# Attention over eight groups of 128 queries, taken in the order 0, 7, 1, 6, 2, 5, 3, 4

## The chip, the core and the metric

The kernel runs on one core of a Trainium2 chip. The metric is the device time of one execution in microseconds (us); lower is better. The core has five engines that run their own instruction lists and wait for each other by semaphores: TensorE (PE, with PEld for its weight loads), VectorE (DVE), ScalarE (ACT), GpSimd (POOL) and SyncE (SP, which only issues DMAs here).

## The reference

One layer of a decoder step over a prompt of 1024 tokens and 8 decode tokens. The part that matters is the prompt's attention: 8 heads of 64, in 2 key heads (kv) of 4 query heads each, over three branches.

```python
def one_block(i):                       # i = 0..7, 128 queries each
    q0 = i * Q_BLOCK
    qb = lax.dynamic_slice_in_dim(q, q0, Q_BLOCK, axis=1)
    ...
    kw = lax.dynamic_slice_in_dim(kv_w_pad, q0, WINDOW + Q_BLOCK, axis=1)
    ...
    return nsa_attend(qb, q_pos, kv_c, kv_s, kw, w_pos, gb)
o = lax.map(one_block, jnp.arange(s // Q_BLOCK))
# nsa_attend: three masked softmaxes per head, weighted by gates and added
return gates[..., 0:1] * o_c + gates[..., 1:2] * o_s + gates[..., 2:3] * o_w
```

The compressed branch (o_c) sees 16 block summaries, the window branch (o_w) the last 512 keys, the selected branch (o_s) all keys up to the query, since 16 blocks of 64 are all there are. Group i therefore has i+1 blocks of 128 keys in the selected branch and min(i, 4)+1 in the window branch. No group depends on another.

## The kernel before

The program is a row of stages with a barrier of all engines between them: norm and projection, pooling, **prompt attention** (the stage of the change), decode attention, merge, MLP. Attention's outputs overwrite the query tile qT in place, each group its own columns.

**Units and blocks.** `units` (L975) lists 32 units (i, kv, br), in the order in which they are worked: for each group i, kv 0 window, kv 0 selected, kv 1 window, kv 1 selected. "Window" (br 0) holds the window keys and the 16 compressed ones. A unit is cut into blocks of up to 128 keys by `key_blocks` (L984): a window unit of group i has min(i, 4)+2 blocks (2 to 6), a selected one i+1 (1 to 8). `blocks` is the flat list of all 148.

**One unit's way through the engines**, for four heads k: PE makes scores (`scores`, L1107, two PSUM buffers in turn), DVE the row maximum and bias (L1276 to L1282), ACT the exponentials into `prob` with their sums (L1185), DVE the softmax share for a pair of heads (`shares`, L1294 to L1296), POOL multiplies prob by share (L1257; in groups 5 to 7 DVE takes one head of each pair of a selected unit, L1300). Then, block by block, PE transposes prob into `pT` (`turn`, L1141), ACT cuts p_hi (L1196), DVE cuts p_lo (L1306), and PE multiplies by the values (`values`, L1153 and L1154).

**The pipeline is one unit deep.** While PE goes through the blocks of unit n, it also issues the four score jobs of unit n+1. `jobs_at(t)` (L997) says which: in a unit of one to three blocks all four (with four or five, the first two) in front of the first transpose, in a longer one a job per block. DVE makes the shares of unit n+1 after it has cut a block: those of a pair whose second job ran in the block before, or, in the unit's last block, in that block. The first transpose of unit n+1 waits until all four heads are scaled.

**Fill.** 192 fill steps of six matmuls each (`fill`, L1077: the merge gates, which are independent of attention) are dealt out over the blocks by a due time made of the block counts, with more for short units (L1012 to L1023). Each gate weight needs a hi cut on ACT (L884) and a lo cut on POOL (L889); the lo cut stands in POOL's list behind the scaling of the unit after the one that holds its step. SP writes each gate sum to DRAM and loads the next weight.

**Next group's queries.** `cut_q` on ACT (L1198, the copy L1202) and DVE (L1309, L1313 and L1314) cuts the next group's queries, behind the last score job of the group, so in the blocks of the window unit of kv 1. It also fixes which columns of qT come next.

Of the kernel before, what the change touches and what calls it, by code (L numbers as in the profile page):

```python
# [27 lines left out]
NB = TP // P  # L28
NCH = 3
CH = T // NCH  # L30
HEADS, KVH, GRP, HD = 8, 2, 4, 64
# [212 lines left out]
def hybrid_step(nc, x_prompt, x_sample, cache_cmp_kv, cache_sel_kv, state_win_kv, state_pool, page_table,  # L244
# [3 lines left out]
    with ExitStack() as root:  # L248
# [380 lines left out]
        def rows_of(kv):  # L629
            return slice(kv * HD, (kv + 1) * HD)  # L630
# [341 lines left out]

        SEL, WIN, CMP = 0, TP, TP + WINDOW + P
        NKP = CMP + NCB
        units = [(i, kv, br) for i in range(NB) for kv in range(KVH) for br in range(2)]  # L975
        NUN = len(units)
        PAIRS = GRP // 2
        RING = 2
# [49 lines left out]
        def gates_of(xs):  # L1028

            return [x // 4 for x in xs if x % 4 == 3]  # L1030
# [5 lines left out]
        with ExitStack() as st:  # L1036
# [18 lines left out]
            qhi_ready, qlo_ready, scores_done, bias_ready, exp_done = (sem(n) for n in ("qhi_ready", "qlo_ready", "scores_done", "bias_ready", "exp_done"))  # L1055
# [6 lines left out]
            with nc.Block() as block:  # L1062
# [13 lines left out]
                def _(pe):  # L1076
# [19 lines left out]
                    def branch(ps, s, kv, g, k0, k1, masks):  # L1096

                        for c in range(k0, k1, 512):
                            e = min(c + 512, k1)
                            inside = [(at, m) for at, m in masks if c <= at < e]  # L1100
                            last = product(ps[:, c - k0:e - k0], kv, g, k_st[:, kv, s, c:e], True, bool(inside))
                            for z, (at_key, m) in enumerate(inside):
                                last = pe.matmul(ps[:, at_key - k0:at_key - k0 + P], identb[:], m[:], start=False,
                                                 stop=(z == len(inside) - 1), skip_group_check=True)
                        return last

                    def scores(n, k):  # L1107
                        i, kv, sel = units[n]
                        job = n * GRP + k
                        ps = sps[job % 2]  # L1110
                        if k == 0 and kv == 0 and not sel:
                            pe.wait_ge(qlo_ready, i + 1)
                        if job >= 2:
                            pe.wait_ge(exp_done, job - 1)
                        if sel:
                            last = branch(ps, 0, kv, k, 0, (i + 1) * P, [(i * P, causal)])
                        else:
                            first = max(0, i - WB) * P
                            branch(ps, 1, kv, k, first, (i + 1) * P, [(i * P, causal)] + ([(first, behind)] if i >= WB else []))
                            whole = i < WB  # L1120
                            c0 = WINDOW + P
                            product(ps[:, c0:c0 + NCB], kv, k, kc_st[:, kv], whole, True)
                            last = pe.matmul(ps[:, c0:c0 + NCB], identb[:], cmask[:, i], start=False, stop=True,
                                             skip_group_check=True)
                        last.then_inc(scores_done, 1)
# [47 lines left out]
                @block.scalar  # L1173
                def _(act):
                    def exps(n, k):
                        i, _, sel = units[n]
                        job = n * GRP + k
                        ps, par = sps[job % 2], n // 2 % 2
                        if k == 0 and n >= 2:
                            act.wait_ge(pT_done, blocks_before[n - 1])  # L1180
                        act.wait_ge(bias_ready, job + 1)
                        nw = (min(i, WB) + 1) * P
                        todo = [(1, 0, (i + 1) * P, SEL)] if sel else [(2, 0, nw, WIN), (0, WINDOW + P, NCB, CMP)]
                        for which, c0, m, to in todo:
                            last = act.activation(prob[:, k, to:to + m], ps[:, c0:c0 + m], ACT.Exp, scale=SCALE,  # L1185
                                                  bias=bias[:, par, k, which:which + 1],
                                                  accum_out=total[:, par, k, which:which + 1])
                        last.then_inc(exp_done, 1)

                    def cut(t):  # L1190
                        n, z = blocks[t]
                        m = key_blocks(n)[z][3]
                        act.wait_ge(pT_done, t + 1)
                        if t >= RING:
                            act.wait_ge(pv_done, t - RING + 1)
                        act.activation(p_hi[0:m, t % RING], pT[t % RING][0:m, :], ACT.Copy).then_inc(phi_ready, 1)  # L1196

                    def cut_q(i):  # L1198
                        if i:
                            act.wait_ge(scores_done, GRP * 2 * KVH * i)  # L1200
                        for kv in range(KVH):
                            act.activation(qd[rows_of(kv), kv], qT[rows_of(kv), :, i * P:(i + 1) * P], ACT.Copy).then_inc(qhi_ready, 1)  # L1202

                    def take(q):

                        act.wait_ge(pv_done, blocks_before[2 * q + 2])
                        act.activation(half[:], out[HD:P], ACT.Copy).then_inc(half_ready, 1)

                    def gate(m):

                        act.wait_ge(gate_done, m + 1)
                        if m >= 2:
                            act.wait_ge(sum_out[m % 2], 16 * (m // 2))
                        act.activation(gsum[:, m % 2], gps[:, 0:CH], ACT.Copy).then_inc(sum_ready, 1)  # L1214

                    cut_q(0)
                    for k in range(GRP):
                        exps(0, k)
                        for m in gates_of(range(k * FIRST // GRP, (k + 1) * FIRST // GRP)):
                            gate(m)  # L1220
                    for t in range(NBL):
                        jobs = jobs_at(t)
                        for z, (n, k) in enumerate(jobs):
                            if z + 1 < len(jobs):
                                exps(n, k)
                            for m in gates_of(steps_after(t, z)):
                                gate(m)
                        cut(t)
                        for n, k in jobs[-1:]:
                            exps(n, k)  # L1230
                            i, kv, sel = units[n]
                            if k == GRP - 1 and kv == KVH - 1 and sel and i + 1 < NB:
                                cut_q(i + 1)
                        for m in gates_of(steps_after(t, len(jobs))):
                            gate(m)
                        if t - 1 in ends:
                            take(ends[t - 1])
                        for u in gate_cuts_at(t):
                            cut_gate_hi(act, u)
                    take(NUN // 2 - 1)  # L1240
# [26 lines left out]
                def _(dve):  # L1267
# [38 lines left out]
                        dve.tensor_tensor(p_lo[0:m, t % RING], pT[t % RING][0:m, :], p_hi[0:m, t % RING].bitcast(F32), ALU.subtract)\  # L1306
                           .then_inc(plo_ready, 1)

                    def cut_q(i):  # L1309
                        dve.wait_ge(qhi_ready, KVH * (i + 1))  # L1310
                        for kv in range(KVH):
                            own, other = rows_of(kv), rows_of(1 - kv)
                            dve.tensor_copy(qd[other, kv], qd[own, kv].bitcast(F32))  # L1313
                            last = dve.tensor_tensor(ql[own, kv], qT[own, :, i * P:(i + 1) * P], qd[own, kv].bitcast(F32), ALU.subtract)  # L1314
                        last.then_inc(qlo_ready, 1)
# [15 lines left out]
                    for t in range(NBL):  # L1331
                        for n, k in jobs_at(t):
                            maxima(n, k)
                        cut(t)
                        if t - 1 in ends:
                            take(ends[t - 1])
                        ready = jobs_at(t - 1) if t and not last_block(t - 1) else []
                        for n, k in ready + (jobs_at(t) if last_block(t) else []):
                            if k % 2:
                                shares(n, k // 2)  # L1340
                        for n, k in jobs_at(t):
                            i, kv, sel = units[n]
                            if k == GRP - 1 and kv == KVH - 1 and sel and i + 1 < NB:
                                cut_q(i + 1)
                    take(NUN // 2 - 1)

        sem.recycle()
# [1086 lines left out]
```

## Time and profile before

| what | value |
|---|---|
| median of three runs | 2073.7 us (2067.61 to 2076.02) |
| profiled execution | 2078.76 us, of which the span from first to last instruction is 2077.0 us |
| granted TensorE clock, mean | 0.933 of full speed |
| PE busy | 1806.8 us, 87% of the span |
| attention stage | 435.8 to 970.3 us |

Busy PE counts matmuls, at either clock; a matmul's time in the trace is longer when the clock is granted at half. In the timeline view a bracket at the end of a line gives the idle time of that engine just before the line, and what ended it.

### The profile page before, as it was taken

What the parts mean: (1) busy time and instruction counts of PE and PEld (TensorE: products, weight loads), DVE (VectorE), ACT (ScalarE), POOL (GpSimd) and SP (SyncE); (2) the same over time, 40 slices, a digit from 0 to 9 for tenths busy, and PEclk for the clock granted to TensorE, in tenths of its full rate; (3) what the DMA queues carried; (4) which work ended last, traced back from release to release, by engine and by line L of the source; (5) the groups of instructions that cost most, each with busy time, mean ns of one, the idle gap of its engine ahead of it and who ended that gap; (6) DMA issues with size and microseconds to landing.
All of it is one profiled execution on the core that took longest, in us unless ns stands there. A gap on an engine that the chain in (4) does not pass through costs nothing. (4 is left out here: it accounts for less than half of the span.)

```text
span 2077.0 us, 26057 instructions
## 1 busy us (share of the span) xinstructions
PE 1806.8 (87%) x10834; PEld 1640.5 (79%) x10834; DVE 759.6 (37%) x1381; ACT 555.9 (27%) x1042; POOL 606.7 (29%) x457
## 2 busy tenths in 40 slices
PE   6899995678889888896799786599999999999996
PEld 2788874467777776774699776599999999999996
DVE  2311114244456555663334468721121112111246
ACT  3200001024445544552224123321022012102312
POOL 1211101014445543441024147322112111211332
PEclk9899997988989998998699998799999999999998
DMA  8343325301110100002254002121111111111412
GB/s 265 82 119 95 98 66 162 88 24 42 45 35 28 35 24 21 21 28 79 84 168 137 32 31 71 32 61 41 51 46 47 48 45 51 42 51 41 132 47 67
DMA packets 210486, 139.24 MB, mean 67 GB/s; under 512 B 53317, under 2 KB 206065, under 8 KB 210329
## 3 DMA queue, kind: packets, MB, share of 16 engines
q1 hardware_dynamic: 195611, 124.14, 20.9%
q10 hardware_dynamic: 14758, 13.44, 2.0%
q8 instruction: 86, 1.41, 0.3%
q14 instruction: 31, 0.25, 0.0%
HBM read 117.95 MB, written 21.92 MB: 67 GB/s over the span
## 5 line engine op out<-in xcount | busy, mean ns | idle before, releaser
L1257 POOL TENSOR_SCALAR prob<-prob,share 128x16 f32<-128x16 f32 (+8 forms) x180 | 198.7, 1122 | 290.0 <-DVE share L1296 290.0
L1971 POOL TENSOR_TENSOR ff_lo<-ff_raw,ff_hi 128x1024 fp32r<-128x1024 f32 x56 | 137.0, 2449 | 481.3 <-ACT ff_hi L1792 481.3
L1087 PE MATMUL gate_ps<-h_hi,gate_w_hi 128*128 128x344 f32 x384 | 144.6, 377 | 17.7 <-ACT gate_sum L1214 10.6
L172 POOL TENSOR_TENSOR w_lo<-w_raw,w_hi 128x512 fp32r<-128x512 f32 (+1 forms) x31 | 55.7, 1801 | 331.3 <-ACT w_hi L168 241.2
L2110 PE MATMUL ff_acc<-h_hi,ff_hi 128*128 128x344 f32 x672 | 142.7, 321 | 0.6 <-DVE relu_c L2257 0.6
L2110 PE MATMUL ff_acc<-h_lo,ff_hi 128*128 128x344 f32 x672 | 142.7, 321 | 0.0
L2110 PE MATMUL ff_acc<-h_hi,ff_lo 128*128 128x344 f32 x672 | 141.9, 320 | 0.0
L1306 DVE TENSOR_TENSOR p_lo<-pT,p_hi 128x512 fp32r<-128x512 f32 (+1 forms) x148 | 101.8, 688 | 106.9 <-ACT p_hi L1196 106.3
L1185 ACT ACTIVATE prob<-scores,bias 128x640 f32<-128x640 f32 (+7 forms) x192 | 105.8, 556 | 96.8 <-DVE bias L1282 58.0
L1196 ACT ACTIVATE p_hi<-pT 128x512 fp32r<-128x512 f32 (+1 forms) x148 | 88.2, 596 | 159.2 <-PE pT L1141 158.4
L1087 PE MATMUL gate_ps<-h_lo,gate_w_hi 128*128 128x344 f32 x384 | 128.6, 335 | 0.0
L1087 PE MATMUL gate_ps<-h_hi,gate_w_lo 128*128 128x344 f32 x384 | 128.5, 335 | 0.0
L1141 PE MATMUL pT<-ident,prob 128*128 128x128 f32 (+1 forms) x592 | 96.9, 289 | 34.1 <-POOL prob L1257 34.1
L2110 PE MATMUL ff_acc<-f_hi,ff_hi 128*128 128x344 f32 x576 | 122.5, 321 | 1.8 <-issue 1.8
L2110 PE MATMUL ff_acc<-f_lo,ff_hi 128*128 128x344 f32 x576 | 122.3, 321 | 0.0
L2110 PE MATMUL ff_acc<-f_hi,ff_lo 128*128 128x344 f32 x576 | 121.7, 320 | 0.0
L1792 ACT ACTIVATE ff_hi<-ff_raw 128x1024 fp32r<-128x1024 f32 x56 | 58.7, 1051 | 217.8 <-DMA ff_raw<-in_w_ff_dram 217.8
L2110 PEld LDWEIGHTS ff_acc<-h_lo,ff_hi 128*128 128x128 f32 x672 | 113.8, 189 | 0.0
L2110 PEld LDWEIGHTS ff_acc<-h_hi,ff_hi 128*128 128x128 f32 x672 | 113.1, 188 | 0.8 <-issue 0.8
L2110 PEld LDWEIGHTS ff_acc<-h_hi,ff_lo 128*128 128x128 f32 x672 | 112.0, 188 | 0.0
L1141 PEld LDWEIGHTS pT<-ident,prob 128*128 128x128 f32 (+1 forms) x592 | 69.3, 142 | 52.7 <-POOL prob L1257 37.3
L2339 DVE TENSOR_SCALAR relu<-ff_acc 128x1032 f32<-128x1032 f32 x28 | 34.5, 1233 | 200.1 <-PE ff_acc L2110 200.1
(368 smaller groups left out, 4087.1 us busy)
## 6 DMA issues: line engine op xcount, KB each, us to landing
ff_raw<-in_w_ff_dram SPq DMA_DIRECT2D x56, 512.0 KB, 4.0
wa_rest<-in_w_ada_dram SPq DMA_DIRECT2D x16, 1024.0 KB, 5.3
gate_spill<-gate_sum SPq DMA_DIRECT2D x48, 172.0 KB, 1.9
gates<-gate_spill SPq DMA_DIRECT2D x16, 516.0 KB, 4.8
wa<-in_w_ada_dram SPq DMA_DIRECT2D x8, 1024.0 KB, 9.8
gate_w_raw<-in_w_in_dram SPq DMA_DIRECT2D x16, 512.0 KB, 4.1
w_raw<-in_w_in_dram SPq DMA_DIRECT2D x30, 256.0 KB, 6.3
xt<-in_x_prompt_dram ACTq DMA_DIRECT2D x4, 1024.0 KB, 9.3
```

The source lines that it names most:

```text
L172: pool.tensor_tensor(self.w.lo[:, s, 0:k], self.w.raw[:, s, 0:k], self.w.hi[:, s, 0:k].bitcast(F32), ALU.subtract).then_inc(self.lo_ready, 1)
L1087: last = pe.matmul(gps[:, 0:CH], a[:, u % 2, k], h[:, k, c * CH:(c + 1) * CH], start=(k == 0 and n == 0), stop=(k == KD - 1 and n == 2))
L1141: last = pe.transpose(pT[t % RING][0:m, g * P:(g + 1) * P], prob[:, g, c:c + m], ident[:])
L1185: last = act.activation(prob[:, k, to:to + m], ps[:, c0:c0 + m], ACT.Exp, scale=SCALE, bias=bias[:, par, k, which:which + 1], accum_out=to ...
L1196: act.activation(p_hi[0:m, t % RING], pT[t % RING][0:m, :], ACT.Copy).then_inc(phi_ready, 1)
L1257: last = pool.tensor_scalar(y, y, share[:, n // 2 % 2, g, which:which + 1], None, ALU.mult)
L1306: dve.tensor_tensor(p_lo[0:m, t % RING], pT[t % RING][0:m, :], p_hi[0:m, t % RING].bitcast(F32), ALU.subtract)\
L1792: act.activation(hi, raw, ACT.Copy).then_inc(wfhi_ready, 1)
L1971: pool.tensor_tensor(lo, raw, hi.bitcast(F32), ALU.subtract).then_inc(wflo_ready, 1)
L2110: last = pe.matmul(accs[s][:, c, 0:CH], w[:, z % SLOTS, k], x[:, k, c * CH:(c + 1) * CH], start=(k == 0 and n == 0), stop=(k == KD - 1 and ...
L2339: dve.tensor_scalar(by_chunk(relu[:]), out(m % 2), 0.0, None, ALU.max).then_inc(ff_taken[m % 2], 1)
```

## The change

The groups are worked in the order 0, 7, 1, 6, 2, 5, 3, 4. Each group keeps its four units one behind the other. All lists (blocks, fill steps, jobs, ends) are made from `units` and follow; where the code used i as a running number it now uses the group's place in the order.

```diff
-        units = [(i, kv, br) for i in range(NB) for kv in range(KVH) for br in range(2)]
+        GROUPS = (0, 7, 1, 6, 2, 5, 3, 4)
+        units = [(i, kv, br) for i in GROUPS for kv in range(KVH) for br in range(2)]
@@
-                            pe.wait_ge(qlo_ready, i + 1)
+                            pe.wait_ge(qlo_ready, GROUPS.index(i) + 1)
@@ cut_q on ACT
-                    def cut_q(i):
-                        if i:
-                            act.wait_ge(scores_done, GRP * 2 * KVH * i)
+                    def cut_q(r):
+                        i = GROUPS[r]
+                        if r:
+                            act.wait_ge(scores_done, GRP * 2 * KVH * r)
@@ its call, on ACT and on DVE
-                            if k == GRP - 1 and kv == KVH - 1 and sel and i + 1 < NB:
-                                cut_q(i + 1)
+                            r = GROUPS.index(i) + 1
+                            if k == GRP - 1 and kv == KVH - 1 and sel and r < NB:
+                                cut_q(r)
@@ cut_q on DVE
-                    def cut_q(i):
-                        dve.wait_ge(qhi_ready, KVH * (i + 1))
+                    def cut_q(r):
+                        i = GROUPS[r]
+                        dve.wait_ge(qhi_ready, KVH * (r + 1))
```

## Rows read from the trace of the kernel before

**Rows 1.** The attention stage, windows view: us, busy by engine, PEclk, DMA share, GB/s.

```profile
435.80:970.30 534.50, 465.49 (x2776) 391.07 (x2776) 287.08 (x716) 249.38 (x624) 231.33 (x194) 0.93 0.11 30
```

**Rows 2.** What PE waited for in the stage, waits view: us, times, longest.

```profile
PE pT L1141 <- POOL prob L1257: 34.1, 21, 3.5
...
PE attn_out L1153 <- DVE p_lo L1306: 7.9, 5, 2.6
```

**Rows 3.** POOL's instructions by shape, lines view: busy, mean ns, idle before.

```profile
L1257 POOL TENSOR_SCALAR prob<-prob,share 128x640 f32<-128x640 f32 x40 | 75.3, 1884 | 84.7 <-DVE share L1296 84.7
...
L1257 POOL TENSOR_SCALAR prob<-prob,share 128x512 f32<-128x512 f32 x16 | 24.9, 1565 | 33.7 <-DVE share L1296 33.7
L1257 POOL TENSOR_SCALAR prob<-prob,share 128x16 f32<-128x16 f32 x64 | 20.9, 327 | 0.0
```

**Rows 4.** From group 1 to 2, timeline: start, us, engine, what, idle before.

```profile
550.32 0.66 PE L1141 MATMUL pT<-ident,prob 128*128 128x128 f32 x4
...
552.92 6.10 POOL L1257 TENSOR_SCALAR prob<-prob,share 128x384 f32<-128x384 f32 x8 [6.52 <-DVE share L1296]
...
554.96 0.33 PE L1093 MATMUL scores<-k_st,qd 128*128 128x384 f32 x1
...
559.08 0.66 PE L1141 MATMUL pT<-ident,prob 128*128 128x128 f32 x4 [2.04 <-POOL prob L1257]
```

**Rows 5.** From group 0 to 1, timeline.

```profile
490.60 0.60 PE L1141 MATMUL pT<-ident,prob 128*128 128x128 f32 x4
...
493.14 4.81 POOL L1257 TENSOR_SCALAR prob<-prob,share 128x256 f32<-128x256 f32 x8 [9.09 <-DVE share L1296]
...
493.67 0.39 PE L1093 MATMUL scores<-k_st,qd 128*128 128x256 f32 x1
...
495.61 0.39 PE L1093 MATMUL scores<-k_st,qd 128*128 128x256 f32 x1 [1.00 <-ACT prob L1185]
...
500.31 0.66 PE L1087 MATMUL gate_ps<-h_hi,gate_w_hi 128*128 128x344 f32 x1 [4.06 <-POOL gate_w_lo L889]
```

**Rows 6.** From group 3 to 4, timeline.

```profile
673.12 8.66 POOL L1257 TENSOR_SCALAR prob<-prob,share 128x640 f32<-128x640 f32 x8 [6.01 <-DVE share L1296]
...
681.83 1.11 PE L1141 MATMUL pT<-ident,prob 128*128 128x128 f32 x4 [3.54 <-POOL prob L1257]
```

**Rows 7.** Within group 7, timeline: a selected unit's scores, then the gate's lo cut.

```profile
931.74 0.39 PE L1093 MATMUL scores<-k_st,qd 128*128 128x512 f32 x1
...
932.65 0.23 PE L1103 MATMUL scores<-causal,identb 128*128 128x128 bf16 x1
...
936.37 0.66 PE L1087 MATMUL gate_ps<-h_hi,gate_w_hi 128*128 128x344 f32 x1 [1.65 <-POOL gate_w_lo L889]
```

**Rows 8.** From group 2 to 3, 4 to 5, 5 to 6, 6 to 7, timeline.

```profile
618.74 1.02 PE L1141 MATMUL pT<-ident,prob 128*128 128x128 f32 x4 [1.86 <-POOL prob L1257]
...
749.17 1.12 PE L1141 MATMUL pT<-ident,prob 128*128 128x128 f32 x4 [3.34 <-POOL prob L1257]
...
823.56 1.05 PE L1141 MATMUL pT<-ident,prob 128*128 128x128 f32 x4 [3.23 <-POOL prob L1257]
...
897.01 0.66 PE L1141 MATMUL pT<-ident,prob 128*128 128x128 f32 x4 [0.32 <-POOL prob L1257]
```

**Rows 9.** The query cut in groups 4 and 6, and PE behind it, timeline.

```profile
728.68 0.51 PE L1153 MATMUL attn_out<-p_hi,v_st 128*128 128x512 f32 x1 [1.35 <-DVE p_lo L1306]
...
874.64 0.61 PE L1153 MATMUL attn_out<-p_hi,v_st 128*128 128x512 f32 x1 [2.61 <-DVE p_lo L1306]
```

**Rows 10.** The stretches behind gaps on PE, windows view, columns as in rows 1.

```profile
500.30:511.00 10.70, 10.70 (x53) 9.90 (x54) 4.25 (x12) 4.05 (x8) 1.98 (x3) 0.72 0.05 18
...
559.10:570.00 10.90, 10.81 (x71) 9.14 (x71) 5.96 (x16) 6.28 (x14) 4.12 (x4) 1.00 0.07 24
...
749.20:757.00 7.80, 7.80 (x42) 6.80 (x43) 4.99 (x10) 5.05 (x9) 2.24 (x1) 0.82 0.01 2
...
874.60:884.00 9.40, 8.75 (x38) 6.54 (x39) 5.78 (x10) 2.27 (x7) 5.35 (x2) 0.64 0.05 19
```

More of the change, by code:

```diff
@@ L1342, in _ @@
                             i, kv, sel = units[n]
-                            if k == GRP - 1 and kv == KVH - 1 and sel and i + 1 < NB:
-                                cut_q(i + 1)
+                            r = GROUPS.index(i) + 1
+                            if k == GRP - 1 and kv == KVH - 1 and sel and r < NB:
+                                cut_q(r)
                     take(NUN // 2 - 1)
```

## The prediction

> **What bounds the kernel now.** The stage first, then what PE waits for in it, then one boundary between two groups at a time. The windows view of the attention stage gives 534.5 us, with PE busy in 465.5 of them at a granted clock of 0.93 [rows 1]. So PE is nearly the bound, and what an order of units can move is the 69 us of idle PE and the low clock: 0.07 x 534.5 = 37 us of full-rate time are not granted. Stages end in a barrier, and the one behind reads attention's outputs, so a microsecond here is a microsecond of the end.
>
> The waits view says that the largest idle item is the transpose of a unit's first block waiting for POOL's scaling: 34.1 us in 21 waits, none over 3.5; PE waiting for p_lo adds 7.9 [rows 2]. The chain behind the first: a unit's four heads must be scaled before its first transpose, and POOL is slow at it: 1884 ns for 640 keys, 1565 for 512, plus 327 for the compressed 16 [rows 3]; four heads of a wide window take 8.66 us in one run [rows 6], of 384 keys 6.10 [rows 4], of 256 keys 4.81 [rows 5]. The chain's cover is what PE has left to do after the shares: the rest of the current unit, and the score jobs that stand ahead of the next transpose.
>
> **What doesn't move.** Units, blocks, matmuls and bytes are the same, the four units of a group stay together, and SP's 48 stores and gate loads hang on the fill steps, whose number per unit comes out as before to within one (4 to 8 in each). So work inside a group costs nothing new. The seven places where one group hands over to the next move, and with them the query cut, the gate cuts and the clock. POOL's scaling and DVE's maxima are the same instructions.
>
> **The seven hand-overs.** The wait at one is max(0, chain of the next window - cover of the current selected unit). In the old order both grow together: narrow windows behind short units, wide ones behind long units. Idle PE at the seven, in order: 1.00 + 4.06 [rows 5], 2.04 [rows 4], 1.86 [rows 8], 3.54 [rows 6], 3.34, 3.23 and 0.32 [rows 8], together 19.4 us. The new ones:
>
> 0 to 7. One block, then a window of 640. In the old trace the block's transposes start at 490.60 and POOL starts 2.54 us later [rows 5]. With 8.66 us of scaling [rows 6] the next transpose can start at 490.60 + 11.2. PE's own work by then: the next unit's first score job started 3.07 us after the transposes, at 493.67 [rows 5], and is now one of 1024 keys, 1.1 us (931.74 to 932.88 [rows 7]): 4.2. Gap 7.0. Behind that transpose comes the fill step that needs gate weight 3, whose lo cut POOL runs after the scaling: 1.65 us for the same pair of places in group 7 [rows 7]. Together 8.6, so +3.5 against 5.06.
>
> 1 to 6. Two blocks, then 640. POOL starts at 552.92 as in the old hand-over from 1 to 2 and ends 8.66 later, 561.6 [rows 4, 6]; PE's own work ends at 554.96 plus one score job of 896 keys, estimated at 1.0 from the 1.1 for 1024 [rows 4, 7]: 556.0. Gap 5.6, +3.5 against 2.04.
>
> 2 to 5. Three blocks, then 640 in place of 512: 4 x (1884 - 1565) = 1.3 us more chain [rows 3], and one score job ahead of the transpose instead of two, some 0.4 less cover (estimated from the same job). 1.86 + 1.7 = 3.5, +1.7. That hand-over ran partly at the low clock, which stretched PE's cover; at full clock the gap could be 5.0, the upper end.
>
> 5 to 3. Six blocks, then 512 in place of 640. The second pair of heads ends it: 2 x 0.32 = 0.6 less [rows 3]: 2.6 against 3.23, -0.6.
>
> 3 to 4 is unchanged (3.54). 4 to 5 is gone: group 4 is last, with nothing to wait for, -3.34. 7 to 1 and 6 to 2: eight and seven blocks cover a 640 window but for 0.32 [rows 8], and the windows now are 256 and 384, so 0: -0.3.
>
> Sum: 3.5 + 3.5 + 1.7 - 0.6 - 3.34 - 0.3 = +4.4 us. The long units' spare cover goes to windows that need little, the short units meet the wide ones.
>
> **The query cut.** Seven before and after. It holds ACT and DVE in the window unit of kv 1 and delays p_lo, so PE idles 1.35 us in group 4 and 2.61 in group 6 [rows 9]. The last group has none: this was 7, now it is 4. Its work is the same for every group; what differs is how much wide exponentials crowd it. Taking group 6's row for group 7: -1.35 + 2.6 = +1.2 (ends 0 and 2.6).
>
> **Gate cuts.** The 1.65 us of rows 7 goes, since in group 7 the step that needs a fresh gate weight now stands in the unit's second block. In the second window unit of group 1 such a step stands among the score jobs, like the 4.06 of rows 5; there PE has one more fill step behind the shares and no wider scaling. I take +1.65, so 0 (ends -1.65 and +4).
>
> **The clock.** After the gap at 500 PE got 0.72 for 10.7 us, after the one at 749 0.82 for 7.8, after the one at 872 0.64 for 9.4, and after 2.04 us at 557 it stayed at 1.00 [rows 10]. Clock not granted is full-rate work put off: 0.28 x 10.7 = 3.0, 0.18 x 7.8 = 1.4, 0.36 x 9.4 = 3.4, mean 2.6, and 0 behind the shortest. The new order has long gaps at 1 to 6 and 2 to 5 and behind group 7's query cut, and loses the one at 4 to 5; the low clock around groups 2 and 3 was there already with a gap of 1.86, and group 7 had low clock of its own. I count one more such stretch net, +2.4 (ends -3.4 and +10.2: one fewer at the highest row, or three more).
>
> *The Trainium skill, "TensorE: Matmul & The Clock Gate", section "HAM oscillation — how this bites in real kernels", says that an idle gap of PE makes the gate fall back, so that the matmuls behind the gap run cold as well. Three of the four stretches in rows 10 agree, the fourth doesn't; by the rule alone each of the three longer gaps would be paid a second time, and the sum would be near that of rival 1.*
>
> **Sum.** 4.4 + 1.2 + 0 + 2.4 = +8.0 us. The profiled execution took 2078.76 us, of it 2077.0 span, 0.24% above the median of the three runs (2073.7), so it would become some 2087 with a span of 2085. For the timed runs I add the same to the median: 2081.7, **2082 us**, 0.4% slower, which is still within 0.5% (10.4 us), about what a measurement of this kernel can tell from no change.
>
> **Rivals.**
>
> 1. *The longer gaps are paid twice.* All three new gaps drop the clock at the dearest row, 3 x 3.4 = 10.2, with only 1.4 back for 4 to 5, and 2 to 5 runs at full clock (+1.5): 4.4 + 1.5 + 1.2 + 10.2 - 1.4 = +15.9, **2090 us, slower**. It decides from two net further stretches at the dear price (4.4 + 1.2 + 6.8 = 12.4). For it: rows 10, and 7.0 us would be twice the longest wait of rows 2 for POOL. Against: each hand-over already has low clock near it, and a stretch at half clock stretches the cover, so gap and clock partly replace each other. Chance 0.33.
>
> 2. *The waiting only changes place.* During a long gap ACT, DVE and POOL catch up with score jobs issued before it, and waits inside the wide group (PE for POOL, 34.1 us in 21 waits [rows 2], most of them inside a group) shrink by what the hand-over lost: 0 in all, **2074 us**, which is also what it would be if the clock gave back 8 us. Against: only one score job of the next unit is issued before such a gap. Chance 0.17, within 0.5%.
>
> 3. *Wide scaling starts early.* If behind a short unit the first pair of heads were scaled as soon as its two exponentials are done, POOL would start half a scaling (4.3 us) earlier at 0 to 7, 1 to 6 and 2 to 5: 4.4 - 13 = -8.6, and the clock would gain one or two stretches at 2.6: some -13, **2061 us, faster**. Against: the shares stand in DVE's list behind the cut of a block that PE transposes after all four score jobs, and POOL ran all eight multiplications in one piece in rows 4 to 6. Chance 0.05.
>
> **How the numbers follow.** The forecast (2076 to 2084) 0.45, rival 1 0.33, rival 2 0.17, rival 3 0.05. Within 0.5%: 0.45 + 0.17 = 0.62; slower 0.33; faster 0.05. The range takes in rivals 1 and 2 and the open ends: the query cut and the gate at their low ends with a full low stretch fewer give 4.4 - 1.65 - 3.4 = -0.7, and the three runs lie 6 us below the median at most: 2068. Above, rival 1 with the gate's 4 us is 2094, and the runs' 2.3 us: 2096. Rival 3 and what lies beyond rival 1 stay outside.
>
> **What would show it.** In the profile after: the first transpose of group 7 with a wait of 6 to 8 us for POOL behind eight multiplications in a row, and then a wait of 1 to 2 for the lo cut; 5 to 6 at 1 to 6; 3 to 5 at 2 to 5; none worth naming where a wide group hands over to a narrow one; no wait of 3.3 where group 4 comes behind anything but 3. The total of transposes waiting for POOL should rise from 34 to some 41 us, the stage from 534.5 to about 543, and everything behind it should keep its length. Wrong would be: waits inside the groups that change by more than 3 us, a stage clock outside 0.91 to 0.93, or POOL starting a wide scaling with two heads only.

## The result, and the profile after

The changed kernel takes 2096.78 us (median of four runs, 2094.76 to 2097.51). The kernel before, run beside it, takes 2074.86 (2067.61 to 2078.29). The ratio is 1.0109 with an interval of 1.008 to 1.0137: 1.1% slower, some 22 us. Forecast were 2082 us and "within 0.5%", with a range of 2068 to 2096. The direction was that of rival 1, and the time lies just above the range.

The profiled execution took 2097.51 us with a span of 2095.7, 18.7 longer than before (that of before was 4 us slower than its median). The windows view of the attention stage after (us, then busy time and count of PE, PEld, DVE, ACT and POOL, PEclk, DMA share, GB/s):

```profile
436.30:989.10 552.80, 472.93 (x2776) 397.96 (x2776) 279.53 (x715) 248.55 (x624) 231.34 (x194) 0.91 0.10 29
```

Against [rows 1] the stage is 18.3 us longer, so 18.3 of the 18.7 are here. The same 2776 matmuls keep PE busy 7.4 us longer (472.93 against 465.49), and PE is idle 10.9 longer (79.9 against 69.0). POOL's and ACT's busy times have not moved. The clock not granted is 0.09 x 552.8 = 49.8 us of full rate against 37.4, 12 more, to some 5 with two digits.

What PE waited for in the stage, waits view (us, times, longest):

```profile
PE pT L1142 <- POOL prob L1260: 50.3, 21, 6.9
...
PE attn_out L1154 <- DVE p_lo L1309: 6.1, 4, 3.1
PE gate_ps L1088 <- POOL gate_w_lo L889: 5.8, 3, 3.6
```

Beside [rows 2] the transposes wait 16.2 us longer for POOL, in as many waits, and PE waits 1.8 less for p_lo. Its waits for ACT's exponentials fell too, from 7.9 to 4.9 us. The places, timeline (start, us, engine, what, idle time of the engine just before):

```profile
496.55 8.65 POOL L1260 TENSOR_SCALAR prob<-prob,share 128x640 f32<-128x640 f32 x8 [11.91 <-DVE share L1299]
...
505.25 1.11 PE L1142 MATMUL pT<-ident,prob 128*128 128x128 f32 x4 [6.90 <-POOL prob L1260]
...
507.56 0.65 PE L1088 MATMUL gate_ps<-h_hi,gate_w_hi 128*128 128x344 f32 x1 [1.19 <-POOL gate_w_lo L889]
...
560.67 0.50 PE L1154 MATMUL attn_out<-p_hi,v_st 128*128 128x512 f32 x1 [3.10 <-DVE p_lo L1309]
...
564.65 1.12 PE L1142 MATMUL pT<-ident,prob 128*128 128x128 f32 x4 [2.54 <-POOL prob L1260]
...
588.98 0.61 PE L1142 MATMUL pT<-ident,prob 128*128 128x128 f32 x4
...
615.40 0.66 PE L1088 MATMUL gate_ps<-h_hi,gate_w_hi 128*128 128x344 f32 x1 [3.57 <-POOL gate_w_lo L889]
...
648.30 1.11 PE L1142 MATMUL pT<-ident,prob 128*128 128x128 f32 x4 [5.62 <-POOL prob L1260]
...
726.32 0.60 PE L1142 MATMUL pT<-ident,prob 128*128 128x128 f32 x4
...
786.71 1.02 PE L1142 MATMUL pT<-ident,prob 128*128 128x128 f32 x4 [5.03 <-POOL prob L1260]
...
862.69 0.66 PE L1142 MATMUL pT<-ident,prob 128*128 128x128 f32 x4 [0.84 <-POOL prob L1260]
...
922.59 0.66 PE L1142 MATMUL pT<-ident,prob 128*128 128x128 f32 x4 [4.40 <-POOL prob L1260]
```

In this order the reader sees: 0 to 7 (eight multiplications in one piece, 6.90 us of waiting, then 1.19 for the lo cut, where [rows 5] had 4.06); group 7's query cut (3.10, beside [rows 9]) and the wait behind it; 7 to 1, with no wait at the transpose; the gate cut in group 1 (3.57); 1 to 6 (5.62, for the 2.04 of [rows 4]); 6 to 2 (none); 2 to 5 (5.03, for the 1.86 of [rows 8]); 5 to 3 (0.84, for 3.23); 3 to 4 (4.40, for the 3.54 of [rows 6]).

The clock, windows view of some stretches (same columns):

```profile
505.30:510.30 5.00, 3.81 (x13) 3.10 (x13) 0.69 (x1) 1.69 (x3) 2.21 (x1) 0.50 0.01 3
510.30:560.60 50.30, 43.79 (x274) 35.54 (x272) 33.54 (x69) 28.07 (x58) 21.26 (x12) 1.00 0.09 25
561.60:575.20 13.60, 11.06 (x44) 9.34 (x42) 3.79 (x11) 4.27 (x12) 2.99 (x1) 0.50 0.00 0
575.40:587.00 11.60, 10.86 (x76) 9.56 (x75) 6.87 (x22) 5.00 (x15) 6.69 (x9) 1.00 0.05 17
648.30:653.70 5.40, 5.40 (x19) 4.60 (x20) 1.43 (x3) 2.18 (x4) 0.00 (x0) 0.50 0.00 0
666.80:674.20 7.40, 7.40 (x29) 5.76 (x30) 1.92 (x5) 2.40 (x7) 2.24 (x1) 0.54 0.00 0
786.80:790.40 3.60, 3.60 (x13) 3.28 (x14) 0.69 (x1) 1.53 (x4) 2.18 (x1) 0.53 0.00 0
841.50:851.70 10.20, 9.21 (x31) 7.26 (x32) 3.25 (x8) 3.15 (x10) 0.93 (x1) 0.50 0.00 0
940.60:947.40 6.80, 6.80 (x25) 5.16 (x25) 1.77 (x4) 2.13 (x7) 1.74 (x1) 0.51 0.00 0
974.70:981.40 6.70, 6.70 (x23) 5.17 (x22) 1.38 (x2) 1.65 (x3) 0.00 (x0) 0.50 0.00 0
```

0.50 is 1.2 GHz, 1.00 is 2.4. Behind the longest gap of all PE had the low level for 5 us, and then 50 us at full clock: no worse than in [rows 10]. The dear stretch begins right behind group 7's query cut and takes in the 2.54 us gap: 13.6 us at 1.2 GHz. In it PE worked on 44 matmuls, at full clock on 76 in the next 11.6 us. Behind the hand-overs 1 to 6 and 2 to 5 the low level lasted 5.4 and some 3.4 us. More stand where no long gap precedes them: at 666.8 the wait before was 1.70 us, at 940.6 it was 1.21. Summed from the stage's first transpose to its end, the trace's clock record has 72 us at 1.2 GHz before, in 12 stretches, and 99 us in 14 after. They grew in groups 7 (3 to 19 us), 6 (10 to 22) and 4 (6 to 17), and fell in group 3 (8 to 0).

### The profile page after: what moved, and what is told of

Its sections match the earlier page's. It is cut to its first block and busy times, and to the rows that moved or that the text cites. A ratio compares the mean times of both kernels' runs of the same rounds, so it can differ in the third digit from the quotient of the medians.

```text
span 2095.7 us, 26057 instructions
## 1 busy us (share of the span) xinstructions
PE 1821.6 (87%) x10834; PEld 1653.2 (79%) x10834; DVE 751.4 (36%) x1381; ACT 555.1 (26%) x1042; POOL 606.6 (29%) x457
## 5 line engine op out<-in xcount | busy, mean ns | idle before, releaser
L1142 PE MATMUL pT<-ident,prob 128*128 128x128 f32 (+1 forms) x592 | 99.4, 294 | 50.3 <-POOL prob L1260 50.3
```

The lines of the kernel that those rows point to most:

```text
L1142: last = pe.transpose(pT[t % RING][0:m, g * P:(g + 1) * P], prob[:, g, c:c + m], ident[:])
```

## The experiments

Four theories, in the terms that the expectations use. **A**: the waits at the hand-overs, and the low clock that stands right behind each, are the loss. **B**: any order but the original one loses, since the rest of the stage is fitted to it. **C**: group 7's query cut, which stalls PE in the middle of its longest group, sets off the low clock. **D**: the fill steps, dealt out by a running due time, fall on other blocks, and the clock follows. Times are medians; a ratio is against the kernel before, run beside it. Times of the whole kernel carry some noise of the stages behind: span less stage is 1538 to 1552 us in the kernels compared here, with no change of code there. "Less than the change" compares with the 2096.78 us above; the change was not run again beside the experiments, and the median of the kernel before moved by 1.7 us between their sets. A trace is that of one execution, which can lie some us from the median; where this matters, its time is given.

### Other orders

Only the tuple changes.

```diff
-        GROUPS = (0, 7, 1, 6, 2, 5, 3, 4)
+        GROUPS = (7, 6, 5, 4, 3, 2, 1, 0)   # first
+        GROUPS = (0, 7, 1, 2, 3, 4, 5, 6)   # second
+        GROUPS = (0, 6, 1, 5, 2, 4, 3, 7)   # third
+        GROUPS = (0, 1, 2, 3, 4, 5, 7, 6)   # fourth
+        GROUPS = (0, 4, 1, 5, 2, 6, 3, 7)   # fifth
```

**Descending.**

> The order 7, 6, 5, 4, 3, 2, 1, 0 and nothing else. Theory A (the wait at a hand-over is the next window's scaling chain less the cover of the selected unit in front of it, and the clock behind it adds about as much again): every long unit stands in front of a window that is no wider, so idle PE at the seven hand-overs falls from 19.4 us before (25 in the changed kernel) to about 7 (3.2 where group 5 hands to 4, 2.6 at 4 to 3, about 1 at 3 to 2). The start costs some 6 us more (wide scores and 8.7 us of scaling before the first transpose) and the end some 2. 2060 to 2075 us. Theory B (what matters is that the order of the original is left: fill and gate cuts no longer fit): slower than before, 2085 to 2100 us.

Measured 2078.45 us against 2076.57 before, ratio 0.9999 (0.9978 to 1.002). Every hand-over now goes from wide to narrow, and in the trace (2082.6 us, the slowest of ten executions) PE is idle 8 us less from the first transpose on (60.9 against 68.9). Over the whole stage it is idle as long as before (68.4 against 69.0), since the start with the widest window costs a first wait of 7.5. The low clock grew from 72 to 81 us, 27 of them in group 7 and 24 in group 4. Neither A alone, which wanted a gain, nor B, which wanted a loss.

**One bad hand-over.**

> The order 0, 7, 1, 2, 3, 4, 5, 6: one short-to-wide hand-over (0 to 7), the rest as before. Theory A: idle 6.9 + 1.2 at 0 to 7 in place of 5.06, the query cut of group 7 (3.1) in place of group 6's (2.6), 6 to 7 (0.3) gone: +3 us idle; with the clock 2078 to 2083 us. If most of the loss of the changed kernel sits in group 7 taken early (18.8 us of low clock there against 3.4 before), +8 to +12: 2083 to 2087 us. Theory B: near the changed kernel, as the fill steps have moved just as far: 2090 or more.

Measured 2092.99, ratio 1.0083 (1.0055 to 1.0111): 16 of the 22 us, with only the hand-over from 0 to 7 made bad and the query cut in group 7. Windows view of its stage:

```profile
435.10:989.10 554.00, 473.35 (x2776) 397.22 (x2776) 285.47 (x715) 247.41 (x624) 231.29 (x194) 0.91 0.10 29
```

A wait of 7 us can't be 16. The time is the one that B wanted, but the other orders here don't lose as B says. The trace (2098.42 us, the slowest of four) has 29 us at 1.2 GHz in group 7 alone. 10.2 of them stand far ahead of the cut, behind a wait of 1.61 us for POOL:

```profile
525.90:536.10 10.20, 10.20 (x38) 8.07 (x37) 2.46 (x5) 4.26 (x12) 0.00 (x0) 0.50 0.01 2
```

After the change the same transposes of group 7, at 525.5, had waited 1.62 us, and the clock stayed at 1.00 (510.3 to 560.6 above). So the length of a wait alone doesn't set off a low stretch.

**All short units before wide ones, group 7 last.**

> The order 0, 6, 1, 5, 2, 4, 3, 7: also alternating, four hand-overs from short to wide, but group 7 stands last, without a query cut. Theory A: the four waits as in the changed kernel (8.1, 5.6, 5.0, 4.4), about 2 at 4 to 3: as the changed kernel within 4 us, 2093 to 2099 us. If the query cut in group 7 (waits of 3.1 and 2.5 us, then 10.6 us of low clock) is what was mis-sized, 5 to 8 us better: 2087 to 2092 us.

Measured 2076.54 against 2076.57, ratio 1.0017 (0.9997 to 1.0036). Its waits view:

```profile
PE pT L1142 <- POOL prob L1260: 45.1, 20, 7.1
```

The median is that of before, but the ten executions fall in two clusters, seven at 2075 to 2078 and three at 2088 to 2089, with nothing between. The waits, nearly as long as after the change, were read in one of the three (2087.92). No trace of one of the seven is on record; that they wait as long is likely, but not shown. The granted clock of the whole execution is 0.934 to 0.937 in the seven and 0.929 to 0.931 in the three; 0.006 of 2076 us is 12 us, about the distance of the clusters.

**Groups 6 and 7 swapped.**

> The order 0, 1, 2, 3, 4, 5, 7, 6: only groups 7 and 6 change places, so no window gets wider behind a shorter unit, and group 7 has a query cut (group 6 has none). Theory C (the cut in group 7 sets off 10 to 14 us of low clock wherever group 7 isn't last): 5 to 10 us slower than before, 2080 to 2086 us. Theory A: as before within 3 us, 2073 to 2079 us.

Measured 2070.98 against 2074.88, ratio 0.9984 (0.9971 to 0.9997). Group 7's query cut in place of group 6's, without a window that gets wider behind a short unit, costs nothing more. So C falls as far as it says that the cut is dearer in group 7. It doesn't fall as the cause of a low stretch: the cut in group 7 is followed by one here too.

```profile
872.04 0.80 PE L1154 MATMUL attn_out<-p_hi,v_st 128*128 128x512 f32 x1 [2.19 <-DVE p_lo L1309]
```

```profile
872.10:882.30 10.20, 9.38 (x34) 6.87 (x35) 6.55 (x12) 2.55 (x7) 5.71 (x2) 0.50 0.05 17
```

Group 7 has 14 us at 1.2 GHz in this trace and 3 before, group 6, which has no cut now, none and 10 before.

**Another mix of short and wide.**

> The order 0, 4, 1, 5, 2, 6, 3, 7: four hand-overs from a short unit to a window of 640 as in the changed order (waits of 8, 5.6, 5.0 and 4.4 us), with group 7 last. Theory C: as before, 2073 to 2080 us, as in the other order with group 7 last. Theory A: the waits and the clock behind them, 2087 to 2097 us.

Measured 2081.85, ratio 1.0042 (1.0028 to 1.0055), 7 us slower. Its waits and its stage:

```profile
PE pT L1142 <- POOL prob L1260: 47.4, 21, 7.2
```

```profile
433.10:970.20 537.10, 460.62 (x2776) 386.38 (x2776) 280.58 (x716) 247.87 (x624) 231.52 (x194) 0.93 0.10 30
```

Waits of 7.19, 6.05, 4.61 and 2.77 us at the hand-overs, and a clock as before (in its fastest execution, 2078.2, which is the profiled one; the others were granted 0.929 to 0.934 over the whole execution, this one 0.937). The time is between the ranges of A and C, and about what the prediction had forecast for the change. With the same kind of hand-overs the loss is none or 12 us in the third order, 7 us here and 22 with the change.

### The waits filled with matmuls that nobody reads

If the low clock is the other half of the loss, work in the waits should bring it back without shortening a wait. In front of a first transpose PE multiplies two operands that lie there into the `pT` buffer which that transpose overwrites; this adds matmuls whose result nobody reads.

```diff
+                        if z == 0 and n in WARM:
+                            if t >= RING:
+                                pe.wait_ge(plo_ready, t - RING + 1)
+                            for _ in range(WARM[n]):
+                                pe.matmul(pT[t % RING][:, 0:CH], k_st[:, 0, 0, 0:P], h_hi[:, 0, 0:CH], start=True, stop=True)
```

**Only at the four hand-overs to a wide group**, 32, 26, 22 and 18 of them, in the changed order.

> The changed kernel with matmuls that nobody reads (k_st x h_hi into the PSUM tile of the coming transposes) in front of the first transpose of the four wide groups: 32, 26, 22 and 18 of them, about three quarters of the waits of 6.9, 5.6, 5.0 and 4.4 us. The wait is the same, but PE isn't idle in it. Theory A with the clock as a full term: the low stretches behind these four waits (10.2, 6.8, 3.4, 3.4 us, some 16 us of them with PE at work) shrink, 5 to 8 us faster than the changed kernel: 2089 to 2092 us. If the wait alone is the loss, no change or up to 1 us slower: 2097 us.

Measured 2091.06, ratio 1.0072 (1.0046 to 1.0099), 5.7 less than the change. The stage of the profiled execution is 11 us shorter than after the change (541.5), at 0.93, and the stages behind it 9 longer. The four long gaps are a part of it, not the whole.

**At every first transpose that had waited 0.8 us or more**, 219 matmuls in all, in the changed order.

> The changed kernel with unread matmuls in front of every first transpose that waited 0.8 us or more, sized at three quarters of each wait: the waits stay, PE works through them, so the granted clock should stay up. If the clock is the amplifier of the waits (theory A's second half), the low clock in the stage falls from 99 us to 40 to 60, worth 15 to 25 us: 2074 to 2084 us. If the low stretches come from something else (the waits for p_lo and the gate copies, which are not filled here), as the run with four places filled: 2088 to 2093 us.

Measured 2072.71 against 2075.50, ratio 0.9982 (0.997 to 0.9994): 24 us less than the change.

**The same in the original order**, 144 of them.

> The same filling in the original order 0 to 7, in front of the first transposes that waited 0.8 us or more there. Low clock from 72 us to 30 to 50, 8 to 18 us faster than before: 2058 to 2068 us. What is then left between the two filled kernels is the waits themselves: 11 to 16 us by theory A.

Measured 2065.0, ratio 0.9937 (0.9915 to 0.996): 10.5 us less than before. The stages of the two, changed order first:

```profile
434.10:955.70 521.60, 476.68 (x2995) 405.34 (x2995) 281.20 (x716) 248.75 (x624) 231.89 (x194) 0.98 0.11 31
```

```profile
438.50:959.90 521.40, 474.08 (x2920) 399.80 (x2920) 286.04 (x716) 249.18 (x624) 231.39 (x194) 0.96 0.11 31
```

This is the run that settles most. With the waits filled in both orders, the clock is 0.98 and 0.96, and the medians are 7.7 us apart in place of 21.9. So some 8 us are waiting that the fill can't shorten, and some 14 went through the clock. That the two profiled stages are equally long says little: the profiled execution of the original order took 2069.16, 4 us over its median. (At an equal clock the changed order's stage would be the longer one too: 0.02 x 520 is 10 us, to some 5 with two digits.)

The Trainium skill, "TensorE: Matmul & The Clock Gate", section "HAM oscillation — how this bites in real kernels", says that an idle gap of PE puts the gate back and that the matmuls behind it run cold. The filled kernels agree: the same waits, occupied, leave 0.98 where they left 0.91. The length of the gap doesn't tell where, though: PE went to 1.2 GHz behind 1.21 us at 940 and stayed at full clock behind the 2.04 us of [rows 10].

### The waits themselves shortened

**VectorE takes one head of each pair** in the first window unit of groups 7, 6 and 5, so POOL scales two heads and not four; changed order.

```diff
+        def dve_wins(n):
+            return n % 4 == 0 and units[n][0] in (7, 6, 5)
...
-                        own = dve_heads(i) if sel else 0
+                        own = dve_heads(i) if sel else int(dve_wins(n))
...
+                            if dve_wins(n):      # PE, before the first transpose
+                                pe.wait_ge(wide_scaled, PAIRS * sum(dve_wins(m) for m in range(0, n + 1, 4)))
...
+                        if not sel and dve_wins(n):
+                            dve.wait_ge(share_ready, n * PAIRS + pair + 1)
+                            y = prob[:, g0, WIN:WIN + (min(i, WB) + 1) * P]
+                            dve.tensor_scalar(y, y, share[:, par, g0, 2:3], None, ALU.mult)
+                            y = prob[:, g0, CMP:CMP + NCB]
+                            dve.tensor_scalar(y, y, share[:, par, g0, 0:1], None, ALU.mult).then_inc(wide_scaled, 1)
```

> The changed kernel with half of the scaling taken off POOL at the three hand-overs to a wide group behind a short one: in the first window unit of groups 7, 6 and 5 DVE scales one head of each pair, POOL the other. Theory A: POOL's 8.7 us becomes 4.4, the waits of 6.9, 5.6 and 5.0 us become about 2.5, 1.2 and 0.7, 13 us less idle PE, and 3 to 8 us of low clock less: 13 to 20 us faster than the changed kernel, 2077 to 2084 us. If the wide hand-overs are not what costs (theory C: the query cut in a wide group and the low clock behind it), at most 5 us: 2091 us or more.

Measured 2076.02 against 2075.58, ratio 1.0001 (0.9987 to 1.0014): 20.8 us less than the change. Waits and stage:

```profile
PE pT L1148 <- POOL prob L1266: 39.3, 21, 4.4
```

```profile
435.70:964.50 528.80, 459.69 (x2776) 386.82 (x2776) 286.99 (x728) 248.37 (x624) 220.20 (x182) 0.94 0.11 31
```

The waits fell by 11 us (0 to 7 from 6.90 to 3.18, 1 to 6 from 5.62 to 1.88, 2 to 5 from 5.03 to 1.27), the time by twice that. **The same edit in the original order:**

> The original order with DVE scaling one head of each pair in the first window unit of groups 5, 6 and 7: the same edit and the same units as in the run that took half of the scaling off POOL in the changed order. There these units stood behind short ones; here they stand behind groups 4, 5 and 6, where PE waited 3.34, 3.23 and 0.32 us. Theory A: 5 to 6 us less idle PE and some low clock, 6 to 11 us faster than before: 2064 to 2070 us, half or less of the 20.8 us that it gave there.

Measured 2073.6, ratio 0.9985 (0.9972 to 0.9997), 2 to 3 us by medians and ratio (1 to 6 by the interval), less than A expected. In the changed order the same edit is worth several times as much.

**The query cut in two halves**, the second half of it a unit later, changed order.

```diff
-                                cut_q(r)
+                                cut_q(r, [0])
+                            if k == GRP - 1 and kv == 0 and not sel and r > 1:
+                                cut_q(r - 1, [1])
```

> The changed kernel with the query cut in two: the half for kv 0 where it was, the half for kv 1 one unit later, so that ACT and DVE are held half as long in the window unit of kv 1. Same work. Theory C (the cut in group 7 and in groups 6 and 5 starts low stretches of 13.7, 10.2 and 10.2 us): 4 us less idle PE and some 10 to 15 us of low clock less, 6 to 12 us faster than the changed kernel, 2085 to 2091 us. Theory A alone: the cut is 1 to 3 us of idle PE, 2094 to 2097 us.

Measured 2082.18, ratio 1.0035 (1.0024 to 1.0046): 14.6 less than the change, more than C expected, although the hand-overs are as long as they were or longer (6.90, 6.26 and 5.99 at 0 to 7, 1 to 6 and 2 to 5). Waits and stage:

```profile
PE pT L1142 <- POOL prob L1262: 51.7, 20, 6.9
PE attn_out L1154 <- DVE p_lo L1311: 1.5, 2, 1.2
```

```profile
433.70:973.90 540.20, 461.99 (x2776) 390.03 (x2776) 281.82 (x718) 248.66 (x625) 231.45 (x194) 0.93 0.10 30
```

Idle PE is 1.7 us less, busy PE 11 us less for the same matmuls. This is the clock, and hardly anything else. But it is not the low stretch behind group 7's cut. The clock of group 7, after the change and here, and the stretch behind the halved cut:

```profile
505.30:589.00 83.70, 72.38 (x420) 60.13 (x421) 46.64 (x106) 40.18 (x94) 34.05 (x23) 0.89 0.06 18
```

```profile
503.10:585.10 82.00, 72.14 (x420) 59.55 (x421) 46.69 (x106) 40.07 (x94) 34.07 (x23) 0.90 0.06 18
559.90:570.10 10.20, 9.29 (x35) 7.66 (x35) 2.06 (x5) 3.56 (x11) 0.86 (x1) 0.50 0.00 0
```

Of the 27 us at 1.2 GHz that went (99 to 72), 3 went in group 7, 12 in group 5, 7 in group 6 and 5 in group 4. **In the original order:**

> The original order with the query cut in two halves, as in the run that cut it in the changed order. Theory C (the cut costs more in the changed order, because group 7 has one there): 3 to 7 us faster than before, 2069 to 2073 us, less than half of what it gave in the changed order (14.6 us). If the cut costs the same in both orders, 12 to 16 us: 2060 to 2064 us.

Measured 2077.84, ratio 1.0014 (1.0001 to 1.0027): no gain, where C wanted 3 to 7 us. **With one bad hand-over** (0, 7, 1, 2, 3, 4, 5, 6):

> The order 0, 7, 1, 2, 3, 4, 5, 6, which took 16 us more than before, with the query cut in two halves. Theory C: most of the 16 us sits behind the cut in group 7, and 8 to 14 us go: 2079 to 2085 us. Theory A: the hand-over from 0 to 7 is what costs, 0 to 4 us go: 2089 to 2093 us.

Measured 2072.91, ratio 0.9994 (0.998 to 1.0008), 20 us less than without, while the wait of 6.90 at 0 to 7 and the 1.19 behind it stand as they were. So the loss of that order was not the wait. By the times it takes the bad hand-over and the whole cut in group 7 together, since either without the other (here, and with groups 6 and 7 swapped) cost nothing. The traces don't place it at the cut alone: of the 44 us less at 1.2 GHz (92 to 48, in executions of 2098.42 and 2071.39) 18 are in group 7 and 14 in group 5.

**Both remedies, changed order:**

> The changed order with both remedies, DVE's half of the scaling at the three wide hand-overs (20.8 us better alone) and the query cut in two halves (14.6 us alone). If they take away different idle time and different low stretches: 2060 to 2064 us. If either takes away the same low clock: 2068 to 2076 us, no better than the first alone by more than 6 us.

Measured 2067.85, ratio 0.9975 (0.9957 to 0.9992): 28.9 less than the change, where the two apart gave 20.8 + 14.6 = 35.4. They overlap; that part of what each gives back is the same low clock is the nearest reading, not a separate measurement.

### The fill steps pinned

Each unit keeps, block by block, the number of fill steps that it had in the original order.

```diff
-            due += even + more / m
-            count = ...
+            count = nsteps[units[n], z]     # counted once over the order 0..7
```

> The changed kernel with the fill steps of every block counted as in the original: each unit keeps its own number of steps per block, only the order of the units differs. Theory D (the steps fall on other blocks, and that is why PE waits some 5 us more inside groups): 4 to 10 us faster than the changed kernel, 2087 to 2093 us. Theories A and C: the same within 3 us, 2094 to 2100 us.

Measured 2092.25, ratio 1.0069 (1.0048 to 1.0091), 4.5 less than the change; the intervals overlap. By the time, that is in the direction of D, and not shown. By the waits more can be said:

```profile
PE pT L1158 <- POOL prob L1276: 45.6, 20, 6.9
```

22.6 of the 45.6 us are at the hand-overs, as after the change (22.8). Inside the groups the transposes waited 23.0 us, against 27.5 after the change and 19.8 before. The two kernels with a remedy above, whose steps fall as after the change, have some 27 there too.

### A version that is faster than both

Original order, query cut in halves, and VectorE scaling one head of each pair in all window units of groups 2 to 7.

```diff
-        GROUPS = (0, 7, 1, 6, 2, 5, 3, 4)
+        GROUPS = (0, 1, 2, 3, 4, 5, 6, 7)
+        def dve_wins(n):
+            return not units[n][2] and units[n][0] >= 2
```

> The original order 0 to 7 with both remedies: DVE scales one head of each pair in all window units of groups 2 to 7, and the query cut is in two halves. Theories A and C: of the 34 us in which PE waits for POOL about half goes, of the 8 us behind the query cut about half, and some low clock with it: 20 to 35 us faster than before, 2040 to 2055 us. If DVE's extra scaling delays p_lo as much as it saves, 2070 us or more.

Measured 2048.62 (2046.82 to 2050.03), ratio 0.9868 (0.985 to 0.9887): 1.3% faster than the kernel before. Waits and stage:

```profile
PE pT L1148 <- POOL prob L1268: 16.5, 13, 2.7
```

```profile
432.40:939.90 507.50, 455.92 (x2776) 381.87 (x2776) 310.18 (x765) 248.86 (x625) 192.05 (x146) 0.95 0.11 32
```

Transposes wait 17.6 us less for POOL than in [rows 2], and the stage is 27 us shorter than in [rows 1].

## Why the prediction was wrong

**The bound and the hand-overs: right.** PE waiting for POOL's scaling is what the order moves. Forecast against measured: 0 to 7 7.0 + 1.65 and 6.90 + 1.19; 1 to 6 5.6 and 5.62; 2 to 5 3.5 (5.0 at full clock) and 5.03; 5 to 3 2.6 and 0.84; 3 to 4 3.54 and 4.40; 7 to 1 and 6 to 2 none and none, but for a wait of 1.00 ahead of a score job at 7 to 1. In sum (the lo cut at 0 to 7 and that 1.00 counted) +5.6 for +4.4. At 2 to 5 the upper end was the true one: the low clock that had stretched PE's cover there (0.50 from 601.8 to 612.0 before) was gone (1.00 from 773.2 to 786.7).

**Work inside a group costs nothing new: wrong.** Transposes inside groups waited 27.5 us for POOL (50.3 less the 22.8 at hand-overs) against 19.8 (34.1 less 14.3), +7.7, mostly in groups 4, 5 and 6. p_lo gives back 1.8 and the waits for ACT's exponentials 3.0, the gate cuts add 1.9 (below). All waits away from the hand-overs make +5.3 where the sum had +1.2. The text named this itself as what would be wrong: "waits inside the groups that change by more than 3 us". The step that failed is that the fill steps were counted per unit, "as before to within one", and not per block: with each block's old number of steps 4.5 of the 7.7 us were gone from the trace. Why the rest grew is open.

**The query cut: near in group 7, wrong in sum.** 3.10 us in group 7 for the 2.6 that was taken. But behind the cuts in groups 6 and 5 PE waited 0.82 and 0.77 us, where it was 2.61 and 2.50 before, so that the cuts gave 1.8 back where the sum had +1.2; why is open. What followed the wait in group 7, the 13.6 us at 1.2 GHz, cost more than the wait.

**Gate cuts: within the ends.** 3.57 us in group 1, where 1.65 was taken, and the 1.65 in group 7 went as forecast: +1.9 for 0.

**The clock: the step that failed most.** The sum had +2.4 (ends −3.4 and +10.2). Measured by three readings: the same matmuls are busy 7.4 us longer; 12 us more of full rate are not granted; and 14 us of the 22 vanish when the waits are filled in both orders. The prediction had counted only low stretches behind the long gaps, at 1.4 to 3.4 us each, and one of them net. Behind the longest gap that price holds (5 us at 1.2 GHz, 2.5 lost), and behind 1 to 6 and 2 to 5 too (5.4 and 3.4 us, 2.7 and 1.7 lost). Behind the query cut in group 7, which it had named as the third place, the low level lasted 13.6 us, PE was busy for 11.06 of them, and 5.5 were lost. And the clock was paid in groups 6 and 4 behind waits of 1.2 to 1.7 us that the sum had not looked at. Low stretches that last on while PE has work, or stand behind waits so short that no row was read for them, were in no term.

**The miss, added up.** In the profiled stages it is 18.3 us for the 8.0 of the sum: the same matmuls 7.4 us longer for a clock term of 2.4, waits away from the hand-overs +5.3 for 1.2, the hand-overs +5.6 for 4.4. So half of the miss is the clock and most of the other half the waits inside the groups. The range did not hold it because none of its ends moved the waits inside the groups. (Its lower end, 2068, is 2067 by its own terms; nothing hangs on that.)

**Rival 1 and its point of decision.** It came nearest. "Two net further stretches at the dear price" was right in size (2 x 3.4 = 6.8 at the least, measured 7 to 14), and its three places had low clock worth 10 us (2.7, 1.7 and 5.5) for its 10.2. That is luck in part: the longest stretch stands behind the shortest of the three gaps (3.10 us), and the rest of the stage gained and lost stretches that it had not counted. **Rival 2** fell: nothing inside the groups made up for the hand-overs; the waits there grew. **Rival 3** fell: POOL scaled eight in one piece (496.55). **Behind the stage** all kept its length (18.3 of 18.7).

**What stays open.** What sets off each low stretch. A alone is refuted by the cut in halves (the waits at the hand-overs stay, 14.6 and 20 us go). C alone is refuted by the swap of 6 and 7 (no loss) and by the trace of the halved cut (the gain is not in group 7). A gap of 6.90 is followed by 5 us of low clock, one of 1.21 by 6.8; one of 1.6 us in group 7 was followed by 10.2 us in one order and by none in another. Either remedy alone brings the low clock back to 72 us or less, that of before, and one kernel's own executions lie in two clusters 12 us apart. This much is shown: the loss is some 8 to 11 us of waiting and the rest low clock; which wait sets it off, by what rule, is not.

## What to carry to other kernels

In a pipeline one unit deep, order the units so that a long one stands ahead of the one with the longest preparation; the wait at each seam can be forecast to a microsecond or two from the timeline. Whatever is dealt out along the order (here the fill steps) has to be compared block by block, not by its sums. Where, as here, the clock changes level a dozen times in a stage, price it over the whole stage and not behind the moved gaps alone, with an uncertainty at least as large as the waits that move. A remedy that shortens the waits at their source (here half of the scaling moved to VectorE) was worth twice its waits in the changed order, and filling the waits of both kernels with matmuls that nobody reads shows how much of a loss is the clock.

## What the runs showed of the hardware

- PE fell to 1.2 GHz behind waits of 1.21 and 1.70 us inside otherwise busy stretches, and stayed at 2.4 GHz behind one of 2.04 in the kernel before. Behind a wait of 1.6 us at the same transposes of group 7 it fell for 10.2 us in the second order and stayed at 1.00 after the change. The low level lasted 5 us behind a gap of 6.90 and 13.6 us behind one of 3.10, with one of 2.54 within.
- 219 matmuls that nobody reads made the changed kernel 24 us faster, 144 the original one 10.5 us.
- The same kernel can have two times: 2075 to 2078 us at a granted clock of 0.934 to 0.937 and 2088 to 2089 at 0.929 to 0.931, in ten executions of the third order. So a single profile can't rank two orders that differ by 12 us.
